# Moving a page load from GpSimd to SyncE, and the expert biases from one load to one per expert

## The edit

All pages of the second half are loaded by SyncE: sequences 2 and 3, then, after the states are stored, sequences 0 and 1, and then the windows. TensorE waits for all of them before group 0. The biases are no longer all in SBUF: three transfers of 4 KB (two of b_gu, one of b_dn) bring those of one expert into one partition each. SyncE issues them for expert 0, ScalarE for the next expert inside the loop. The bias product takes one row of ones and one bias row instead of 32 rows, and VectorE's copy of the one-hot row goes.

```diff
@@ -336,7 +336,6 @@
         over = part(small, 630, [5])
         logits, above, equal, ranks, gate, place = (part(nsa_flat, 96 * n, [3, NE]) for n in range(6))
         select = part(nsa_flat, 96 * 6, [4, NE])
-        own_row = part(nsa_flat, 704, [CAP])
         rounds_i = ctx.enter_context(nc.sbuf_tensor("rounds_i", [1, 2], I32))
         mixT = part(qT[:, :, :, :].rearrange("p r h n -> p (r h n)"), 0, [KD, NT])
         mix_t = part(hi[:, :, :].rearrange("p t n -> p (t n)"), 0, [2, 2, NT])
@@ -478,13 +477,11 @@
                                  start=True, stop=True, skip_group_check=True)
             last.then_inc(scores_done, 1)
 
-        def load_rows(eng, s, b4, loaded):
-
-            b = 4 * s + b4
-            for q in range(NPG):
-                page = eng.value_load(page_ids[0:1, b * NPG + q:b * NPG + q + 1], min_val=0, max_val=NPOOL - 1)
-                eng.dma_start(slc_rows[s][:, b4, q, :, :],
-                              ins["cache_slc_kv"][0, bass.ds(page, 1)].rearrange("o r v g d -> (o r) v (g d)")).then_inc(loaded, 16)
+        def load_bias(eng, e):
+
+            for n in range(2):
+                eng.dma_start(bias[32 + 32 * n:33 + 32 * n, :], ins["b_gu"][0, bass.ds(e, 1), n * DF:(n + 1) * DF]).then_inc(bias_loaded, 16)
+            eng.dma_start(bias[96:97, :], ins["b_dn"][0, bass.ds(e, 1), :]).then_inc(bias_loaded, 16)
 
         def rounds_of(eng):
 
@@ -544,19 +541,26 @@
             for b in range(DB):
                 sp.dma_start(S0[:, b, :, :], ins["state_hgrn"][0, b].rearrange("h k v -> k h v")).then_inc(S0_loaded, 16)
 
+            def load_rows(s, b4):
+                b = 4 * s + b4
+                for q in range(NPG):
+                    page = sp.value_load(page_ids[0:1, b * NPG + q:b * NPG + q + 1], min_val=0, max_val=NPOOL - 1)
+                    sp.dma_start(slc_rows[s][:, b4, q, :, :],
+                                 ins["cache_slc_kv"][0, bass.ds(page, 1)].rearrange("o r v g d -> (o r) v (g d)")).then_inc(rows_loaded[s], 16)
+
             def load_window(s, b4):
                 sp.dma_start(win_rows[s][:, b4, :, :, :],
                              ins["cache_win_kv"][0, 4 * s + b4].rearrange("(j p) v g d -> p j v (g d)", p=P)).then_inc(win_loaded, 16)
 
             sp.wait_ge(c_done, 6)
-            load_rows(sp, 0, 0, rows_loaded[0])
-            load_rows(sp, 0, 1, rows_loaded[0])
+            load_rows(0, 0)
+            load_rows(0, 1)
             sp.wait_ge(fill_done, 2)
             load_gates(2)
-            load_rows(sp, 0, 2, rows_loaded[0])
+            load_rows(0, 2)
             sp.wait_ge(fill_done, 4)
             load_gates(3)
-            load_rows(sp, 0, 3, rows_loaded[0])
+            load_rows(0, 3)
             for b4 in range(4):
                 if b4 % 2 == 0:
                     sp.wait_ge(fill_done, 6 + b4)
@@ -565,8 +569,11 @@
             load_gates(4)
             load_gates(5)
             sp.wait_ge(state_p_stored, 16)
-            load_rows(sp, 1, 2, rows_loaded[1])
-            load_rows(sp, 1, 3, rows_loaded[1])
+            load_rows(1, 2)
+            load_rows(1, 3)
+            sp.wait_ge(states_stored, 16 * DB)
+            load_rows(1, 0)
+            load_rows(1, 1)
             sp.wait_ge(fill_done, 12)
             for b4 in range(4):
                 load_window(1, b4)
@@ -600,8 +607,8 @@
             load_piece(4, 0, 4)
             load_piece(5, 0, 5)
             sp.wait_ge(c_done, 6)
-            sp.dma_start(w_router[:, :, :], ins["w_router"][0].rearrange("(k p) n -> p k n", p=P)).then_inc(params_loaded, 16)
-            sp.dma_start(b_router, ins["b_router"].partition_broadcast(P).rearrange("p a n -> p (a n)")).then_inc(params_loaded, 16)
+            sp.dma_start(w_router[:, :, :], ins["w_router"][0].rearrange("(k p) n -> p k n", p=P)).then_inc(router_loaded, 16)
+            sp.dma_start(b_router, ins["b_router"].partition_broadcast(P).rearrange("p a n -> p (a n)")).then_inc(router_loaded, 16)
             sp.wait_ge(ab_done, KD)
             load_piece(0, 0, 0)
             load_piece(1, 0, 1)
@@ -611,9 +618,7 @@
             load_piece(2, 0, 2)
             load_piece(3, 0, 3)
             sp.wait_ge(h_ready, 6)
-            for n in range(2):
-                sp.dma_start(bias[32 + 32 * n:64 + 32 * n, :], ins["b_gu"][0, :, n * DF:(n + 1) * DF]).then_inc(params_loaded, 16)
-            sp.dma_start(bias[96:128, :], ins["b_dn"][0]).then_inc(params_loaded, 16)
+            load_bias(sp, 0)
             sp.wait_ge(logits_done, 3)
             load_piece(7, 1, 1)
 
@@ -637,8 +642,9 @@
             load_group(group, lambda n: NE - 4 + n, last=True)
             sp.wait_ge(piece_free, group * (4 * PIECES) + (2 * NSLOT + 1 + PIECES))
             for n, name in enumerate(("ln2_g", "ln2_b")):
-                sp.dma_start(ln2[n], ins[name].partition_broadcast(P).rearrange("p a n -> p (a n)")).then_inc(params_loaded, 16)
-
+                sp.dma_start(ln2[n], ins[name].partition_broadcast(P).rearrange("p a n -> p (a n)")).then_inc(ln2_loaded, 16)
+
+            sp.wait_ge(bias_loaded, more * (48 * NE) + 48 * (NE + 1))
             for t in range(2):
                 sp.wait_ge(y_ready, 2 * t + 2)
                 sp.dma_start(outs["y_p"][0, t * P:(t + 1) * P, :], y_rows[:, t, :]).then_inc(y_stored, 16)
@@ -1040,9 +1046,7 @@
                     if n == 13:
                         pe.wait_ge(fill_copied, 12)
                     if i == 0:
-                        pe.wait_ge(rows_loaded[s], 16 * NPG * (2 if s else 4))
-                    if n == 12:
-                        pe.wait_ge(pool_rows_loaded, 16 * NPG * 2)
+                        pe.wait_ge(rows_loaded[s], 16 * NPG * 4)
                     if i == 8:
                         pe.wait_ge(win_loaded, 64 * (s + 1))
                     for j in range(4):
@@ -1157,7 +1161,7 @@
             out_product(1)
             turn_h(0)
             out_product(2)
-            pe.wait_ge(params_loaded, 32)
+            pe.wait_ge(router_loaded, 32)
             router_product(0)
             out_product(3)
             turn_h(1)
@@ -1244,17 +1248,17 @@
                                              ring_gu[slot][:, k % 2, c0:c0 + 512], start=(k == 0), stop=False, skip_group_check=True)
                     if k % 2:
                         last.then_inc(piece_free, 1)
-                pe.wait_ge(sel_ready, i + 1)
+                pe.wait_ge(bias_loaded, i * 48 + 48)
                 pe.wait_ge(ye_copied, i + 1)
                 gather_sample(i + 1)
                 for half in range(2):
-                    pe.matmul(psum[5][half * CAP:(half + 1) * CAP, :], own_row[96:128, :],
-                              bias[96:128, half * 512:(half + 1) * 512], start=True, stop=False, skip_group_check=True)
+                    pe.matmul(psum[5][half * CAP:(half + 1) * CAP, :], C("ones")[96:97, 0:CAP],
+                              bias[96:97, half * 512:(half + 1) * 512], start=True, stop=False, skip_group_check=True)
                 for n in range(2):
-                    rows = slice(32 + 32 * n, 64 + 32 * n)
+                    row = slice(32 + 32 * n, 33 + 32 * n)
                     for half in range(2):
-                        last = pe.matmul(psum[2 + n][half * CAP:(half + 1) * CAP, :], own_row[rows, :],
-                                         bias[rows, half * 512:(half + 1) * 512], start=False, stop=True, skip_group_check=True)
+                        last = pe.matmul(psum[2 + n][half * CAP:(half + 1) * CAP, :], C("ones")[row, 0:CAP],
+                                         bias[row, half * 512:(half + 1) * 512], start=False, stop=True, skip_group_check=True)
                 last.then_inc(gu_done, 1)
                 pe.wait_ge(pgT_copied, i + 1)
                 combine(i, 0)
@@ -1291,7 +1295,6 @@
             keep_busy(1)
             turn_rows(0)
             keep_busy(1)
-            pe.wait_ge(params_loaded, 80)
             rounds = rounds_of(pe)
             with pe.Fori(0, rounds) as r:
                 with pe.Fori(0, NE // 4) as e4:
@@ -1557,7 +1560,7 @@
                     act.wait_ge(gu_done, n)
                 act.activation(xe, psum[1][:, :].rearrange("p (c n) -> p c n", c=4), ACT.Copy).then_inc(xe_copied, 1)
 
-            def expert(i):
+            def expert(i, after):
                 act.wait_ge(g_ready, i + 1)
                 act.wait_ge(act_ready, i + 1)
                 act.activation(sg, g_lim, ACT.Sigmoid, scale=1.702).then_inc(sg_ready, 1)
@@ -1566,6 +1569,8 @@
                 act.wait_ge(piece_free, i * PIECES + PIECES)
                 act.activation(act_T, psum[4][:, :].rearrange("p (c n) -> p c n", c=4), ACT.Copy).then_inc(act_copied, 1)
                 take_turned(i + 1)
+                act.wait_ge(gu_done, i + 1)
+                load_bias(act, after)
                 act.wait_ge(piece_free, i * PIECES + 2 * PIECES)
                 act.wait_ge(comb_done, i * 3 + 3)
```

(28 more changed lines are left out.)

## What the kernel has to compute

```python
def _moe(x, w_router, b_router, w_gu, b_gu, w_dn, b_dn):
...
    def expert_block(args):
        xb, e = args
        h = xb @ w_gu[e] + b_gu[e]
        gt = jnp.minimum(h[:, :D_FF], SWIGLU_LIMIT)
        up = jnp.clip(h[:, D_FF:], -SWIGLU_LIMIT, SWIGLU_LIMIT)
        return ((up + 1.0) * (gt * jax.nn.sigmoid(SWIGLU_ALPHA * gt))) @ w_dn[e] + b_dn[e]
...
        jp = jnp.minimum(sel, npb - 1)
        phys = page_table[bi, jp // r] * r + jp % r
        from_pool = pool_blocks[layer, phys, :, :, gi, :]
...
```

## Baseline

| what | before |
|---|---|
| median time of 3 runs | 1459.98 us (1459.61 to 1460.18) |
| profiled execution, its own time | 1459.61 us |
| its span in the profile | 1457.5 us |
| TensorE busy | 1403.4 us (96%) |
| VectorE / ScalarE / GpSimd busy | 408.2 / 302.8 / 83.4 us |
| DMA moved | 476.59 MB, mean 327 GB/s |
| chain that ended last | PE 81%, DMA 13%, DVE 3%, ACT 2% |

### One profiled run, no edit

How to read it: one execution, slowest core, us unless ns; L and a number is a source line. 1 busy time by engine, 2 the same in 40 slices (tenths; PEclk the granted TensorE clock), 3 DMA queues, 4 the chain that set the end, 5 groups by cost and what they waited for, 6 DMA issues and landing times.

```text
span 1457.5 us, 20075 instructions
## 1 busy us (share of the span) xinstructions
PE 1403.4 (96%) x7629; PEld 641.8 (44%) x7629; DVE 408.2 (28%) x888; ACT 302.8 (21%) x517; POOL 83.4 (6%) x120
## 2 busy tenths in 40 slices
PE   9999999988899999999999999999999999999994
PEld 6666667865566533333333333333333333333331
DVE  0335531463224521221121122112211211121116
ACT  1125431253331221111111111111111111111111
POOL 0011300201200000000000000000000000000000
PEclk9999999999999999999999999999999999999997
DMA  8921250345679489999999999999999999999992
GB/s 283 293 94 50 87 176 28 112 134 161 206 184 365 191 334 426 429 427 429 429 428 429 428 429 428 429 428 429 429 427 429 429 429 428 429 429 428 429 427 102
DMA packets 77471, 476.59 MB, mean 327 GB/s; under 512 B 9490, under 2 KB 37458, under 8 KB 52658
## 3 DMA queue, kind: packets, MB, share of 16 engines
q1 hardware_dynamic: 73184, 464.85, 78.8%
q0 software_dynamic: 2288, 9.51, 1.9%
q10 hardware_dynamic: 1954, 1.63, 0.3%
HBM read 471.54 MB, written 8.59 MB: 329 GB/s over the span
## 4 chain that ended last, share of the span: by engine, by line
PE 81%; DMA 13%; DVE 3%; ACT 2%; issue 1%; SPq 0%; DVEq 0%; ACTq 0%
PE bank L1243 25%; PE bank L1276 13%; DMA big<-in_w_gu 11%; PE bank L784 8%; PE bank L1215 4%; PE bank L1194 4%; PE bank L960 3%; PE bank L735 2%; PE bank L719 2%; PE bank L1110 2%; PE bank L1123 2%; PE bank L1187 2%; PE bank L1205 1%; PE bank L1265 1%; DMA big<-in_cache_win_kv 1%; PE bank L716 1%
## 5 line engine op out<-in xcount | busy, mean ns | idle before, releaser
L1243 PE MATMUL bank<-big,gates 128*64 128x512 f32 x1536 | 337.8, 594 | 5.6 <-DMA big<-in_w_gu 5.1
L1243 PEld LDWEIGHTS bank<-big,gates 128*64 128x64 f32 x1536 | 108.0, 137 | 217.1 <-issue 203.9
L1276 PE MATMUL bank<-big,gates 128*64 128x512 f32 x768 | 170.1, 595 | 0.0
L2239 DVE TENSOR_SCALAR gates<-bank 128x512 f32<-128x512 f32 x32 | 22.1, 692 | 436.0 <-PE bank L1256 436.0
L784 PE MATMUL bank<-big 128*128 128x417 f32 (+2 forms) x384 | 115.5, 458 | 0.0
L1563 ACT ACTIVATE gates<-gates 128x512 f32<-128x512 f32 x32 | 20.2, 630 | 453.7 <-DVE gates L2239 453.7
L1276 PEld LDWEIGHTS bank<-big,gates 128*64 128x64 f32 x768 | 53.0, 137 | 114.1 <-issue 114.1
L2262 DVE TENSOR_TENSOR work<-work,bank 128x512 f32<-128x512 f32 x128 | 82.1, 683 | 42.5 <-PE bank L1215 42.5
L784 PEld LDWEIGHTS bank<-big 128*128 128x128 f32 x384 | 71.7, 189 | 38.7 <-issue 19.5
L1634 POOL TENSOR_TENSOR gates<-gates,nsaT 128x192 f32<-128x192 f32 x64 | 31.4, 512 | 995.6 <-PE bank L1286 862.0
L1215 PE MATMUL bank<-gates 64*128 64x512 f32 x264 | 74.2, 640 | 0.8 <-ACT gates L1573 0.8
(11 more groups left out here) (368 smaller groups left out, 1454.3 us busy)
## 6 DMA issues: line engine op xcount, KB each, us to landing
big<-in_w_gu SPq DMA_DIRECT2D x96, 2048.0 KB, 23.9
big<-in_w_dn SPq DMA_DIRECT2D x48, 2048.0 KB, 27.2
front_rows<-in_w_gu SPq DMA_DIRECT2D x16, 2048.0 KB, 23.2
front_cols<-in_w_gu SPq DMA_DIRECT2D x16, 2048.0 KB, 24.6
front_rows<-in_w_dn SPq DMA_DIRECT2D x8, 2048.0 KB, 28.4
front_cols<-in_w_dn SPq DMA_DIRECT2D x8, 2048.0 KB, 29.8
big<-in_w_in SPq DMA_DIRECT2D x5, 2048.0 KB, 8.1
big<-in_cache_cmp_kv SPq DMA_DIRECT2D x64, 128.0 KB, 2.6
```

The source lines that it names most:

```text
L1243: last = pe.matmul(psum[2 + n][half * CAP:(half + 1) * CAP, :], xe[:, k % 4, (k // 4) * CAP:(k // 4 + 1) * CAP], ring_gu[slot][:, k % 2, c ...
L1276: last = pe.matmul(psum[5][half * CAP:(half + 1) * CAP, :], act_T[:, k % 4, (k // 4) * CAP:(k // 4 + 1) * CAP], ring_dn[slot][:, k % 4, ha ...
```

## A guess before measuring

It took the sequential chain behind the late window reads, then full DMA engines in the expert loop, as the bound. 4.3 us (pages) + 2 (bias transfers) + 0.5 (clock) = 6.8 us, giving 1466.8 us, range 1462 to 1473.

## On the chip

The edit cost 1.1% of the run time.

The kernel after takes 1475.2 us (median; 1474.3 to 1478.09) against 1460.08 us, a ratio of 1.0107 with an interval of 1.0095 to 1.0118: 15.1 us slower. Forecast were 1466.8 us, 1473 at most. The direction was right, the size was not. The profiled executions, from which all rows are, took 1475.69 us after and 1459.61 us before, 16.1 us apart.

A forecast was written before the change was run, and what follows sets the result against it.

The forecast's parts named there:

- the price of the bias transfers: Expert loop: bias rows join the full DMA stream, 0.9 us by bytes, 3.4 us by packets on each engine; 2 us taken.
- The page move: Sample attention, second half: SyncE issues all 32 pages, window reads start about 4.3 us late, carried to the end.
- The one-row product: Expert loop, TensorE: the bias products keep their columns and their time; no cost added.
- VectorE's copy: VectorE: the dropped copy was off the path; no gain counted.
- its slack: Expert loop: ScalarE has over 7 us of slack for issuing the bias transfers; no cost added.
- The half microsecond for a lower clock behind the longer wait: TensorE, after the longer wait in sample attention: a lower clock adds 0.5 us.
- The rival: Sample attention: SyncE issues pages faster, done by 390.5 us, and small transfers hide, leaving 1460.5 us; same time given 0.12.
- Its other half: Expert loop: the small bias transfers hide in the stream, part of the no-slowdown case of 1460.5 us; same given 0.12.

## Review

### Why the direction was right and the size wrong

**Main cause.** The kernel takes 15.1 us longer, by the spans of the two traces 16.4 us. 14.0 of the 16.4 us were lost in the expert loop, because each 4 KB bias row is one unsplit transfer, and all 96 of them go through the same one of the 16 DMA engines. That engine gets 12 KB an expert more than the others. In a stream that keeps all engines full (428 GB/s, share 1.01) it can't catch up: 32 x 12 KB at 429/16 = 26.8 GB/s are 14.7 us, and the loop grew by 14.0 us. Five measurements show it. The 96 transfers added only 192 packets: by the counts of small packets, one for the row and one for the only engine that takes part. With the bias change made alone the kernel took 1473.03 us against 1459.8 us. With half of each row loaded, by as many transfers, the loop grew by 6.7 us. With the rows written to other partitions but still unsplit it grew by 14.9 us. And behind the end of the stream the work of about one engine went on from 1437 to 1446 us (33, 27 and 20 GB/s, shares 0.08, 0.06 and 0.05), where before the change the rate fell from 400 to 15 GB/s within 6 us and to 0 behind that. By the Trainium skill (DMA: Bandwidth & Descriptors, Why a DMA increments its semaphore by 16 and not by 1) a transfer uses the largest number of engines up to 16 that divides the outermost dimension that isn't one on both of its sides, and software can give a contiguous row such an outer dimension so that it is spread; on ScalarE's and SyncE's queues the lowest-numbered engines are taken. Whoever counts the row's 1024 values as that dimension gets 16 engines, and the measurement decides against it: two packets for the row as it is, 32 for one in 16 parts with gaps. The traces agree too with its being always the same engine; which one it is no row here shows.

**The step that failed: the price of the bias transfers, forecast at 2 us, measured at 14.0 us.** The prediction divided 0.38 MB by the rate of all 16 engines (0.9 us), and as an upper case put a 36 ns packet on each engine for every transfer (3.4 us); it took 2 us. Both assume that a transfer spreads evenly. That assumption was never looked at. The bytes were right, the divisor was wrong by 16: 0.9 x 16 = 14.7 us, the unrounded numbers taken. Nor was it a fixed cost of small transfers, since halving their bytes halved the loss.

**The page move: forecast 4.3 us, measured 2.6 us when made alone** (1462.36 against 1459.8 us, 1.6 to 4.1 us by the interval). The forecast was that the window reads start 4.3 us late, that TensorE's turns of the pages end 4 us late as well, and that this shift goes to the end as it is. The start held: SyncE took 36.32 us for 32 pages, done at 395.16 us where 394.8 was forecast, and the windows were asked for 4.7 us late. But the wait that binds changed. TensorE had waited 3.20 us for the windows after it had finished the pages; now it waits 6.12 us for the last page, then works through pages and windows without waiting for the latter. It comes to the windows near 404.4 us (the second four of the eight turns that begin at 403.85 us) instead of 400.84, 3.6 us late. The rest of the gain is the clock: the same work on the windows took 5.6 us before, from 400.84 us to the start of the last score product at 406.41, and 4.5 us after, from 404.4 to 408.88. Before, it stood right behind the wait of 3.20 us, at a granted clock of 0.61 and then 0.76, and one group of eight score products took 1.94 us; after, it stood behind 7 us of page turns, at 1.00, and such a group took 1.07 us. So the end of this part moved by 2.47 us, and the first expert product by 2.3 us. One trace can't fix this better than by some 2 us: with the bias change alone, the pages as before, the first expert product came 1.5 us late too.

**The smaller terms.** The one-row product cost TensorE what the 32-row product did (613 ns a matmul in both). VectorE's copy was off the path: no bias product had waited for it. ScalarE issued its three transfers in its slack (it waited 242.3 us for TensorE right behind them between 540 and 1400 us, as before), and no product waited for a bias. The half microsecond for a lower clock behind the longer wait isn't found: the granted clock was 0.71 from 390 to 400 us, while TensorE was busy for 3.88 us of the 10, and 0.95 in the next ten, where the kernel before had 1.00 and then 0.83. The low stretch moved from the windows to the pages, and on the windows the clock gave time back. The rival, that SyncE would be quicker with GpSimd's queue silent, failed: 32 pages took 36.32 us, 1.13 us each, against 1.11 before. Its other half, that the small transfers hide, failed with the 14.0 us.

**What the lag does in time.** With eight slots in the ring the other engines can run ahead of the late one; how far, no row shows. At 900 to 1000 us a piece took 30.5 us from issue to landing instead of 24.6; at 1200 to 1300 us it was 32.7 instead of 31.7, so by then the lag hardly shows in this time. TensorE waits for the pieces longer: 12.7 + 3.7 us on w_gu pieces between 540 and 1400 us, where it was 4.4 + 1.5 us before. The mean rate stays at 428 GB/s through all of this, so it can't warn of it.

**Open.** Splitting the row wasn't enough. Cut in 16 parts with gaps, in the same partition, the loop grew by 11.2 us; with those rows in partitions 36, 68 and 104 instead of 32, 64 and 96 by 6.4 us; spread over 16 partitions by 3.7 us. In all three each transfer had 32 packets, 16 of them small, so all three were spread alike. The loss then follows how much goes into one place. By the Trainium skill (SBUF - State Buffer, Door 1: The DMA port swizzle) partitions 64 and 96 share one of 16 ports, so that the port gets 8 KB an expert, and 36, 68 and 104 lie on three ports. By bytes at 26.8 GB/s, a sixteenth of the stream's rate, that would be an estimated 9.8 and 4.9 us, beside 11.2 and 6.4 measured. The trend agrees; the remaining 1.4 to 1.5 us, perhaps a cost of 256 B parts, is not settled. Each partition got the same bytes in both, so it is not the partition by itself but something that the old ones share; that it is the port no row here shows.

### What to carry to other kernels

Before a small load goes into a stream that fills all DMA engines, ask over how many engines it is split and how many places it lands in, and price it by the busiest engine: bytes over one sixteenth of the rate if it is a single unsplit row. Count packets per transfer in the queue's row to see it; the mean rate and the DMA share don't show it, but a thin tail behind the stream's end does, and so does a longer time from issue to landing, if it is compared with a kernel without the small load. Where a load moves off one wait, recompute which wait ends last instead of carrying the old one's shift to the end.

### What the runs showed of the hardware that was not expected

- 12 KB an expert in unsplit rows, 0.1% of the 12.6 MB that an expert streams, made the loop 1.6% longer (914.0 against 900.0 us).
- A row split into 16 parts but written into one partition still cost 11.2 us against 3.7 us for the same number and size of parts in 16 partitions, so the place written is a limit beside the number of engines.
- Parts of a transfer that lie side by side were joined: 2146 packets, as without them. With a gap of 32 B behind each there were 5026.
